# A two-layer encoder trunk on eight cores: lead in the state-space layer, projection order in the even layer, and where the squares of norms are added

### What is the reference?

```python
# even layer
proj = rmsnorm(h) @ e_w_in                        # 1024 -> 4 x 512: a_u, a_v, b_a, b_g
out_a = gelu(a_u) * (W_masked @ layernorm(gelu(a_v)) + b)        # 128-position blocks
out_b = silu(layernorm(causal_conv31(b_a * sigmoid(b_g)) + cb))
h = h + concat(out_a, out_b) @ e_w_out
# odd layer, between the two attention + feed-forward pairs
u = rmsnorm(h) @ o_w_in                           # 1024 -> 512
x_t = a * x_{t-1} + B u_t                         # complex diagonal, 32 groups x 64 states
y = Re(C x_t) + d_skip * u                        # d_skip * u is the direct path
o = gelu(y) @ o_w_out                             # 512 -> 2048
h = h + o[:, :1024] * sigmoid(o[:, 1024:])
# after each of the two layers
h = h + softmax(q k^T / 16) v @ wo                # 4 heads, 256 memory tokens
h = h + (silu(n @ wg) * (n @ wu)) @ wd            # n = rmsnorm(h), 1024 -> 2816 -> 1024
# at the end: rmsnorm(h)
```

### What does the change do?

1. Odd layer: state input and scan run two tiles ahead of the output (bu(i+2) after y(i)). The direct path moves into the output's matmuls: per block of 128, two matmuls with a diagonal matrix (the high and the low bf16 part of d_skip), in place of a scaled copy on ScalarE and an addition on VectorE. Gelu now reads the output from PSUM, and the shuffle back brings its bf16 result. The shuffled input gets three buffers, the state two, the gates three, the residual four; the output projection may use all eight banks. Sums for later norms stand elsewhere, and the scores, softmax and turning of the first attention tiles move into the last odd tiles.
2. Even layer: the a_u projection and the next norm's sums stand ahead of the output projection of the tile before, and ScalarE's gelu of a_u follows the squares.
3. Norms of F0 and F1 (tiles 1 to 7), the first of L1 and the eight final ones: GpSimd adds the eight squares one after the other, and TensorE does one matmul instead of eight.

```diff
 def pe_even(self, pe, i):
...
-        if i > 0:
-            self.pe_even_out(pe, i - 1)
-        self.pe_sums(pe, ("L0", i + 1) if i + 1 < NT else ("C0", 0), range(8))
         if i == 0:
             pe.wait_ge(self.wi_in[3].s, self.wi_in[3]["all"])
         for fc in range(4):
             self.group(pe, ("au", i, fc), "a", lambda dc: self.l0_wi[:, 3, dc, fc * 128:(fc + 1) * 128], lambda dc: xn[:, dc, :], 8)
+        self.pe_sums(pe, ("L0", i + 1) if i + 1 < NT else ("C0", 0), range(8))
+        if i > 0:
+            self.pe_even_out(pe, i - 1)
...
+    def pe_presum(self, pe, key):
+        pe.wait_ge(self.G.s, self.G[("pre",) + key + (7,)])
+        pb = self.open(pe, ("rms",) + key, "a")
+        pe.matmul(pb, self.ones_bf[:], self.sq[:, 3, :], start=True, stop=True).then_inc(self.P.up(("sqr",) + key + (7,)))
+
+    def pool_presum(self, g, key):
+        V, A, G = self.V, self.A, self.G
+        b = BEFORE[key]
+        acc = self.rstd[:]
+        g.wait_ge(V.s, V[("fin", b[1], 7) if b[0] == "FN" else ("xn",) + b + (7,)])
+        for dc in range(1, 8):
+            g.wait_ge(A.s, A[("sq",) + key + (dc,)])
+            if dc > 1:
+                g.wait_ge(G.s, G[("pre",) + key + (dc - 1,)])
+            o = self.sq[:, 3, :] if dc == 7 else acc
+            g.tensor_tensor(o, self.sq[:, 0, :] if dc == 1 else acc, self.sq[:, dc % 4, :], ALU.add).then_inc(G.up(("pre",) + key + (dc,)))
...
 def pe_gate_up(self, pe, li, u, nxt):
-        n0, n1 = (12, 14) if li == 0 else (16, 18)
+        at = 14 if li == 0 else 19
...
-            if li == 1 and u > 0 and hc in (4, 6):
-                self.pe_sums(pe, ("FN", u - 1), range(0, 4) if hc == 4 else range(4, 8))
-            if nxt is not None and hc in (n0, n1):
-                self.pe_sums(pe, nxt, range(0, 4) if hc == n0 else range(4, 8))
+            if li == 1 and u > 0 and hc == 6:
+                self.pe_presum(pe, ("FN", u - 1))
+            if nxt is not None and hc == at:
+                self.pe_presum(pe, nxt)
...
 def pe_odd(self, pe):
...
-        self.pe_u(pe, 1)
+        self.pe_u(pe, 2)
+        self.pe_bu(pe, 1)
         for i in range(NT):
             self.pe_y(pe, i)
-            if i + 1 < NT:
-                self.pe_bu(pe, i + 1)
+            if i + 2 < NT:
+                self.pe_bu(pe, i + 2)
             if i == 0:
-                self.pe_sums(pe, ("L1", 2), range(8), LOW)
-            if i + 2 < NT:
-                self.pe_u(pe, i + 2)
-            if i == NT - 1:
+                self.pe_sums(pe, ("L1", 3), range(8), LOW)
+            elif i + 3 < NT:
+                self.pe_u(pe, i + 3)
+            if i == NT - 2:
                 for b in range(4):
                     self.pe_scores(pe, 1, 0, b)
+            if i == NT - 1:
+                self.pe_ahead(pe, 1, 0)
             self.pe_odd_out(pe, i)
...
 def pe_y(self, pe, i):
...
                 pe.matmul(o, m(self.kab[:, 0, q]), us[:, q, :], start=True, stop=False)
+                for k2 in range(2):
+                    pe.matmul(o, self.dd[:, k2, q, :], us[:, q, :], start=False, stop=False)
...
 def act_odd(self, a):
...
-                a.activation(self.yev[:, 4 * k:4 * k + 4, :], self.bank_of(("y", i, k)).rearrange("p (j n) -> p j n", j=4), AF.Copy).then_inc(A.up(("ev", "y", i, k)))
+                a.activation(self.gys[:, 4 * k:4 * k + 4, :], self.bank_of(("y", i, k)).rearrange("p (j n) -> p j n", j=4), AF.Gelu).then_inc(A.up(("ev", "y", i, k)))
...
 def dve_odd(self, v):
...
+            if i + 1 < NT:
+                self.dve_back(v, i + 1, 0)
...
-            v.wait_ge(self.yb_in.s, self.yb_in[i])
-            for cc in range(4):
-                y = self.yb[:, cc, :]
-                v.tensor_tensor(y, y, self.du[i % 2][:, cc, :], ALU.add).then_inc(V.up(("yd", i, cc)))
-            if i < last:
-                self.dve_scan(v, i + 1, i)
+            if i + 1 < NT:
+                self.dve_back(v, i + 1, 1)
             if i + 2 < NT:
+                self.dve_rotate(v, i + 2)
+                self.dve_scans(v, i + 2, i)
...
```

More of the change, by code:

```diff
@@ L34 @@
 BEFORE = {k: (NORMS[n - 1] if n else None) for n, k in enumerate(NORMS)}
+PRE = [(ps, i) for ps in ("F0", "F1") for i in range(1, NT)] + [("L1", 0)] + [("FN", i) for i in range(NT)]
 GAIN = {"L0": G_E, "C0": G_CA, "F0": G_FFN, "L1": G_O, "C1": G_CA + 8, "F1": G_FFN + 8, "FN": G_FIN}
@@ L45, in slot @@
     if ps == "C1":
[L46 to L51, removed]
+        return (1, 0, 3)[i % 3]
+    if ps == "L1" and i == 1:
+        return 2
+    return (i + 1) % 2
 class Sig:
@@ L151, in build @@
             self.ca = []
-            for li, (o, pt, q) in enumerate(((88, 141, 137), (0, 132, 144))):
+            for li, (o, pt, q) in enumerate(((88, 141, 137), (0, 132, 148))):
                 self.ca.append((at("cm%d" % li, [128, 8, 1024], BF16, o), at("cvw%d" % li, [128, 8, 1024], BF16, o + 16),
@@ L163, in build @@
             self.w1 = at("w1", [128, 64, 128], BF16, 8)
[L164 to L168, removed]
+            self.rot = at("rot", [128, 3, 1024], F32, 24)
+            self.t = [at("t%d" % k, [128, 1024], F32, 36 + 4 * k) for k in range(4)]
+            self.u16 = at("u16", [128, 4, T], BF16, 52)
+            self.ush = [at("ush%d" % k, [128, 16, 128], BF16, 56 + 4 * k) for k in range(3)]
+            self.xs = [at("xs0", [128, 2, 16, 64], BF16, 68), at("xs1", [128, 2, 16, 64], BF16, 136)]
             self.w2 = at("w2", [128, 2, 16, 8, 32], BF16, 88)
             self.l1_wo = at("l1_wo", [128, 4, 2048], BF16, 104)
[L171 to L175, removed]
+            self.kab = at("kab", [128, 2, 16, 4, 32], BF16, 120)
+            self.dd = at("dd", [128, 2, 16, 128], BF16, 128)
+            self.gys = at("gys", [128, 16, 128], BF16, 140)
+            self.gy = at("gy", [128, 4, T], BF16, 144)
+            self.gate = [self.scr[:, 0, :], self.scr[:, 1, :], at("scr2", [128, T], F32, 152)[:]]
             self.ring = [at("ring0", [128, 8, 1024], BF16, 154), at("ring1", [128, 8, 1024], BF16, 170), at("ring2", [128, 8, 1024], BF16, 72)]
@@ L205, in build @@
             self.G = self.sig("pool_out")
-            self.xin = [[self.sig("x_in%d%d" % (s, c)) for c in range(4)] for s in range(3)]
-            self.xst = [[self.sig("x_st%d%d" % (s, c)) for c in range(4)] for s in range(3)]
+            self.xin = [[self.sig("x_in%d%d" % (s, c)) for c in range(4)] for s in range(4)]
+            self.xst = [[self.sig("x_st%d%d" % (s, c)) for c in range(4)] for s in range(4)]
             self.rin = [self.sig("r_in%d" % c) for c in range(4)]
@@ L211, in build @@
             self.bs_in = self.sig("bs_in")
-            self.ush_in = [self.sig("ush_in%d" % k) for k in range(2)]
-            self.yb_in = self.sig("yb_in")
+            self.ush_in = [self.sig("ush_in%d" % k) for k in range(3)]
+            self.gy_in = self.sig("gy_in")
             self.consts_in = self.sig("consts_in")
@@ L360, in sync @@
                 self.load_x(sp, "F1", u + 2, ("F1", u))
-        for s in range(2):
+        for u in (NT - 2, NT - 1):
+            s = slot("F1", u)
             for c in range(4):
-                sp.wait_ge(self.xst[s][c].s, self.xst[s][c]["F1", NT - 2 + s])
+                sp.wait_ge(self.xst[s][c].s, self.xst[s][c]["F1", u])
     def load_r(self, sp, i):
@@ L377, in sync_odd @@
         P, V, A, G = self.P, self.V, self.A, self.G
-        self.send_u(sp, 1)
-        self.load_x(sp, "L1", 2, ("F0", NT - 1))
-        self.load_x(sp, "L1", 3, ("L1", 0))
+        self.load_x(sp, "L1", 3, ("F0", NT - 1))
+        self.send_u(sp, 2)
         self.load_r(sp, 0)
+        self.load_x(sp, "L1", 4, ("L1", 2))
         for i in range(NT):
             sp.wait_ge(A.s, A["ev", "y", i, 3])
-            self.unshuffle(sp, self.yb, self.yev, self.yb_in, i)
-            if i + 2 < NT:
[L386 to L389, removed]
+            if i > 0:
+                sp.wait_ge(P.s, P["gg", i - 1, 7])
+            self.unshuffle(sp, self.gy, self.gys, self.gy_in, i)
+            if 0 < i and i + 3 < NT:
+                self.send_u(sp, i + 3)
+            if i + 3 < NT:
+                nxt = ("L1", i + 5) if i + 5 < NT else ("C1", i + 5 - NT)
+                self.load_x(sp, nxt[0], nxt[1], ("L1", i + 3))
+            if i + 1 == NT:
+                self.load_x(sp, "C1", 2, None)
             for c in range(4):
@@ L392, in sync_odd @@
                 sp.dma_start(out=self.res_d[i][:, 2 * c:2 * c + 2, :], in_=self.xC[:, 2 * c:2 * c + 2, :]).then_inc(self.rst[c].up(("L1", i), 16), 16)
+            if i == 0:
+                self.send_u(sp, 3)
             if i + 1 < NT:
                 self.load_r(sp, i + 1)
-        for c in range(4):
-            sp.wait_ge(self.rst[c].s, self.rst[c]["L1", NT - 1])
-        self.load_x(sp, "C1", 2, None)
     def send_u(self, sp, i):
         P, A = self.P, self.A
[L401 to L404, removed]
+        sp.wait_ge(A.s, A["ev", "u", i, 3])
+        if i >= 3:
+            sp.wait_ge(P.s, P["y", i - 3, 3])
```

(164 more changed lines are left out.)

165 lines of the change are left out of this document (67 added, 98 removed).

### Where does the old version spend its time?

The page is one execution under the profiler, slowest core; times in us unless marked ns, Lnnn a source line. Parts: engine busy times, 40 slices in busy tenths (PEclk is TensorE's granted clock), DMA queues, the critical chain, the costliest instruction groups (busy, mean ns, idle before and its releaser), DMA issues.

```text
span 3765.7 us, 49200 instructions; the slowest of 8 cores (3715.0 to 3765.7 us)
## 1 busy us (share of the span) xinstructions
PE 3295.8 (88%) x17160; PEld 1598.4 (42%) x17160; DVE 1423.5 (38%) x2390; ACT 1198.0 (32%) x2346; POOL 239.3 (6%) x190
## 2 busy tenths in 40 slices
PE   2428989978999999999998678758999999999998
PEld 1204544534444444444444344424444444444443
DVE  3604444545642212222214466745652222222222
ACT  1234554544531221112211334434532322223221
POOL 2030000000000000000000122311000000000000
PEclk9668999989999999999998788879999999999999
DMA  7770424247753111110113645546662110111101
GB/s 142 150 211 18 101 63 106 59 116 168 190 143 74 31 40 45 45 40 17 34 45 110 183 133 152 149 120 162 177 171 56 45 45 1 45 45 45 45 1 45
DMA packets 149133, 336.11 MB, mean 89 GB/s; under 512 B 66208, under 2 KB 82720, under 8 KB 141600
## 3 DMA queue, kind: packets, MB, share of 16 engines
q1 hardware_dynamic: 141120, 256.90, 22.7%
q0 software_dynamic: 7776, 76.06, 10.9%
HBM read 256.91 MB, written 115.87 MB: 99 GB/s over the span
## 4 chain that ended last, share of the span: by engine, by line
PE 70%; DVE 8%; DMA 8%; SPq 6%; ACT 4%; issue 3%; DVEq 0%; ACTq 0%; POOL 0%; POOLq 0%
PE ps L543 64%; SPq L272 4%; PE ps L535 2%; DMA scr_m<-stg 2%; PE ps L684 2%; DMA mask<-c_mask 1%; ACT sq L898 1%; ACT bsh L1032 1%; DVE scr L1561 1%; DMA yb<-yev 1%; DMA scr_vw<-stg 1%; PE ps L866 1%; PE ps L738 1%; DMA xB<-scr_res 1%; DMA scr_w<-w1r 1%
## 5 line engine op out<-in xcount | busy, mean ns | idle before, releaser
L543 PE MATMUL ps<-xn,wgu 128*128 128x512 bf16 x5632 | 1228.7, 379 | 3.2 <-DVE xn L1201 2.6
L543 PEld LDWEIGHTS ps<-xn,wgu 128*128 128x128 bf16 x5632 | 551.2, 98 | 670.8 <-issue 7.8
L1118 ACT ACTIVATE scr<-ps 128x512 f32<-128x512 f32 x352 | 210.0, 597 | 1311.0 <-PE ps L543 1310.3
L543 PE MATMUL ps<-hid,wdn 128*128 128x512 bf16 x2816 | 612.0, 379 | 0.0
L1506 DVE TENSOR_TENSOR hid<-scr,ps 128x512 bf16<-128x512 f32 x352 | 242.1, 688 | 975.3 <-PE ps L543 768.1
L543 PEld LDWEIGHTS ps<-hid,wdn 128*128 128x128 bf16 x2816 | 275.8, 98 | 332.6 <-issue 1.4
L543 PE MATMUL ps<-xn,l_wi 128*128 128x512 bf16 x1024 | 249.8, 403 | 23.1 <-DVE xn L1201 11.3
L543 PE MATMUL ps<-gy,l_wo 128*128 128x512 bf16 x512 | 150.6, 451 | 111.8 <-DVE scr L1561 66.5
L543 PE MATMUL ps<-cpt,cvw 128*128 128x512 bf16 x1024 | 233.5, 388 | 5.7 <-ACT cpt L1094 5.7
L543 PE MATMUL ps<-cm,xn 128*128 128x512 bf16 x1024 | 223.9, 379 | 0.0
L535 PE MATMUL ps<-sq,ones_bf 128*128 128x512 bf16 x448 | 134.9, 392 | 91.7 <-ACT sq L898 78.5
(11 more groups left out here) (259 smaller groups left out, 2792.0 us busy)
## 6 DMA issues: line engine op xcount, KB each, us to landing
xA<-scr_res SPq DMA_DIRECT2D x68, 512.0 KB, 6.9
xB<-scr_res SPq DMA_DIRECT2D x68, 512.0 KB, 7.7
scr_res<-xC SPq DMA_DIRECT2D x60, 512.0 KB, 4.1
xC<-scr_res SPq DMA_DIRECT2D x56, 512.0 KB, 8.6
scr_res<-xA SPq DMA_DIRECT2D x52, 512.0 KB, 4.3
scr_res<-xB SPq DMA_DIRECT2D x48, 512.0 KB, 4.0
wgu<-ffn_gu POOLq DMA_DIRECT2D x22, 1024.0 KB, 14.6
wdn<-ffn_dn POOLq DMA_DIRECT2D x8, 1408.0 KB, 30.6
```

The source lines that it names most:

```text
L543: i = pe.matmul(pb, lhs(k), rhs(k), start=k == 0, stop=k == n - 1)
L1118: a.activation(self.scr[:, hc % 2, :], self.bank_of(("ga", li, u, hc)), AF.Silu).then_inc(A.up(("ev", "ga", li, u, hc)))
```

### What were the times without the change?

| | us |
|---|---|
| median of three runs | 3756.33 |
| the profiled execution's own time | 3767.2 |
| its span (slowest core; cores 3715.0 to 3765.7) | 3765.7 |
| TensorE busy | 3295.8 (88%) |
| VectorE busy | 1423.5 (38%) |
| ScalarE busy | 1198.0 (32%) |
| GpSimd busy | 239.3 (6%) |

### What happened to the run time?

New time over old: 0.953, so faster.

The changed kernel takes 3572.44 and 3573.58 us; the kernel before takes 3741.8 and 3756.33 us. The ratio is 0.953, with a 95% interval of 0.9451 to 0.961.

The account below looks back on a forecast made before the run. The prediction took TensorE, busy 88% of the span, to bound the kernel. From 3756 us it took off 45 (even layer), 33 (norms) and 75 (odd layer) to reach 3603, and predicted 3605 us, range 3555 to 3660.

Parts of the forecast that it names:

- The odd layer's term: Odd layer: 8 to 10 us off over each of seven tiles and some more at both ends, taken as 75 us.
- TensorE's own work was about 45 us a tile: Odd layer: TensorE's own work per tile, before the direct path's matmuls are added, out of a tile of 56.1 us.
- both ends: Start and end of the odd layer: some more gain, as softmax and turning start earlier; no separate size given.
- The direct path's cost: Odd layer: the diagonal adds 32 matmuls of 128 columns per tile, an estimated 1.7 us, double at the low clock.
- The step that TensorE becomes the limit: Odd layer: TensorE limits a tile at 46 to 48 us, above VectorE's floor near 39 us.
- The even layer's term: Even layer: 7 us of projection matmuls ahead of the 7.4 us wait for the shifted branch take 45 us off.
- The norms' term: 23 norms: eight matmuls become one, 35 us of TensorE; only the last norm is exposed, some 2 us; net 33 us.
- The fear that GpSimd's additions come too late: All 23 norms expose their 14 us, costing 317 against 153 won, about 3920 us; any slower result had 0.03.

### Why the prediction came close and where its sum was off

The forecast was 3605 us, about 150 us less than before, and the kernel took 3573 us, 183 us less. The direction and all three causes were right; the three terms were 45, 75 and 33 us, and they measured about 54, 108 and 26 us (mean of the cores).

**Main cause.** The odd layer gives most of the gain, because two tiles of lead open a loop. Before, the output of a tile, its shuffle, an addition on VectorE, and the rotation, scan and back-rotation of the next tile followed one another, and only then could the next output be made; a tile took 56.1 us while TensorE was busy for 44.4 us and VectorE for 37.3 (one tile of the kernel before; the columns are stretch, length, then TensorE, weight load, VectorE, ScalarE and GpSimd busy, granted clock, DMA share, GB/s):

```profile
2157.70:2213.77 56.07, 44.41 (x265) 24.93 (x264) 37.34 (x47) 22.62 (x37) 16.46 (x8) 0.85 0.50 141
```

With the direct path on TensorE and one tile of lead the layer's stage took 450.9 us; with two tiles of lead it takes 376.1, and before the change it took 473.5. So about 75 of the 97 us come from the lead, and the other 22.6 from the rest of the layer's edits together. The lead needs its companions: with two tiles of lead but the output projection back on four banks the stage took 393.1 us, 17 us more. Nothing was run with two tiles of lead and the direct path still on VectorE, so what moving the path gives under the lead was not measured.

**The odd layer's term was mis-sized: 75 us forecast, about 108 measured.** The difference is made of -97.4 us in the layer, -21.4 in the attention behind it and about 11 us for a later first output (5.6 more in the stage before, in which the sums save 5.5). The step that failed is "TensorE's own work was about 45 us a tile", to which the direct path was added for a floor of 46 to 48 us. That work was read from a trace in which TensorE waited for the gates in the middle of its output projection, and it was inflated by those waits. This is TensorE's timeline of one output projection before (start, us, operation; in brackets the idle time before it and what ended it):

```profile
2183.18 5.07 PE L543 MATMUL ps<-gy,l_wo 128*128 128x512 bf16 x16 [2.50 <-ACT du L1145]
2194.05 6.44 PE L543 MATMUL ps<-gy,l_wo 128*128 128x512 bf16 x16 [5.80 <-DVE scr L1561]
2200.91 1.89 PE L543 MATMUL ps<-gy,l_wo 128*128 128x512 bf16 x8 [0.42 <-DVE scr L1561]
2202.98 1.89 PE L543 MATMUL ps<-gy,l_wo 128*128 128x512 bf16 x8 [0.18 <-DVE scr L1561]
2206.34 1.89 PE L543 MATMUL ps<-gy,l_wo 128*128 128x512 bf16 x8 [1.47 <-DVE scr L1561]
2208.40 1.89 PE L543 MATMUL ps<-gy,l_wo 128*128 128x512 bf16 x8 [0.18 <-DVE scr L1561]
```

And this is one after:

```profile
2209.65 9.01 PE L588 MATMUL ps<-xn,l_wi 128*128 128x512 bf16 x32
2218.49 13.98 PE L588 MATMUL ps<-gy,l_wo 128*128 128x512 bf16 x64
2233.32 1.02 PE L561 MATMUL ps<-sq,ones_bf 128*128 128x512 bf16 x4 [0.85 <-DVE scr L1644]
```

The same 64 matmuls count as 19.1 us busy before (5.07 + 6.44 + 4 x 1.89) and 14.0 us after. Sixteen of them took 6.44 us behind a wait of 5.8 us, where an even run takes 16 x 0.218 = 3.5 us: the granted clock over those sixteen was 0.55, so TensorE ran for most of them at 1.2 GHz instead of 2.4, and over the whole projection after it was 1.00. The granted clock of a whole tile rose from 0.85 to 0.88. So a tile's own work, forecast at 46 to 48 us with the direct path, was 42.2 us, less than the 44.4 without it before, and the middle tiles came to about 44.7 us, 11.4 less than before, where 8 to 10 had been forecast. From the first output to the last the layer is 427.6 - 345.9 = 81.7 us shorter; 44.8 of them lie in the four steps from the second output to the sixth and 25.3 in the last step between two outputs, where the lead leaves TensorE no state input to do and its waits fell from 26.8 to 1.0 us (mean of the cores). The other 26 us or so lie behind the last output, less what the later first output costs; softmax and turning of the first attention tiles now lie inside the odd layer there, but no run put them back alone. For both ends the forecast had left 5 to 19 us.

**The direct path's cost** was forecast at 1.7 us a tile, and without its matmuls the outputs took 5.9 us in place of 7.6, and the middle tiles came 1.6 us sooner. The step that TensorE becomes the limit is borne out by that.

**The even layer's term was right in kind and small: 45 forecast, 54 measured.** With the old order put back, alone, the stage returned from 528.1 to 581.6 us. The 7.4 us that TensorE waited per tile for the shifted branch are gone, but short new waits came (12.4 us for the next tile's gated halves and, on the core of the profile, 8.5 us for one fill of the convolution's input). Added up as the mean of the cores, TensorE's idle time in the stage fell from 82.3 to 40.5 us, 42 less, near the 45 of the forecast; the other 13 us are time in which it works, 487.6 us in place of 500.2 for the same matmuls. Most of what it had lost there stands behind the old wait:

```profile
432.41 1.87 PE L543 MATMUL ps<-ga,l_wo 128*128 128x512 bf16 x4 [7.47 <-DMA bs<-bsh]
434.06 1.56 PE L543 MATMUL ps<-bs,l_wo 128*128 128x512 bf16 x4
435.46 1.03 PE L543 MATMUL ps<-ga,l_wo 128*128 128x512 bf16 x4
```

In this stretch of TensorE's timeline before, the first four matmuls after the wait took 1.87 us and the next four 1.56, where four at the full clock take 1.03 us; the eight cost 435.46 - 432.41 = 3.05 us in place of 1.73, an estimated 9 us over the seven waits. The granted clock over these eight was 0.55 and over the next 4.8 us 1.00; over 290 to 820 us it was 0.94 before and 0.97 after. The forecast priced a wait at its length alone, and the waits of 5.8 and 7.5 us shown here cost their length and the slow matmuls behind them. (Behind the waits of 0.2 to 1.5 us in the odd tile above, the matmuls ran at the full clock.) The page "TensorE: Matmul & The Clock Gate" of the Trainium skill, in its part on the clock gate, has the idle array at 1.2 GHz and the busy one at 2.4 GHz; the stretches at a granted clock of 0.5 and 1.00 in these traces, with matmuls 0.43 and 0.22 us apart, agree with that.

**The norms' term was a little large: 33 forecast, about 26 measured.** With the sums back on TensorE the second feed-forward took 20.7 us longer, as 98 matmuls of 0.218 us should, and the first only 5.5 us longer where 12 had been counted. The work saved is there in every later tile (1.5 us each); most of the missing part is a wait in the first tile of that feed-forward, where the squares that GpSimd adds up now stand early, wait for the load of the next tile and hold up ScalarE's gates, so that TensorE waits 1.3 to 8.9 us on every core. The forecast had no term for that; whether the squares could stand later was not run. The fear that GpSimd's additions come too late did not come true: TensorE waited for them once, for 3.2 us, at the very last norm, where 2 had been forecast. They took 1.16 us each, not the 1.97 us of the forecast.

### What carries over to other kernels?

When no engine is full and every tile costs the same, look for the loop that closes from one tile to the next, and buy it open with lead (a second state buffer, a third input buffer) before shaving operations. Price a wait of TensorE like those of 5.8 and 7.5 us here at its length and the half-speed matmuls behind it, and take the work that remains without the wait from a stretch that has none. Sums that TensorE makes with a matrix of ones can go to an idle GpSimd if a whole feed-forward stands between their inputs and their use; look also at what the moved inputs, here ScalarE's squares, have to wait for in their new place.

### What was not expected of the hardware?

The same kind of GpSimd addition (512 columns, two operands in SBUF) ran at different speeds. These are the groups of the additions for norms and of the residual additions in the kernel after (count, then shortest, median and longest ns, first and last start):

```profile
L580 POOL TENSOR_TENSOR rstd<-rstd,sq x115: 1152/1156/1159, 1099.6 to 3552.8; 128x512 f32<-128x512 f32 x115
```

```profile
L511 POOL TENSOR_TENSOR xC<-xC,scr x64: 1255/1270/3261, 2072.2 to 2407.5; 128x512 f32<-128x512 f32 x64
```

In the feed-forward, where VectorE's operations read one operand from PSUM, all take 1152 to 1159 ns. In the odd layer, where VectorE multiplies and scans with two operands in SBUF, they take up to 3261 ns, and before the change their median was 2114 ns. The page "SBUF — State Buffer" of the Trainium skill, in "SBUF: two separate sides", says that VectorE and GpSimd share one port pair and that an operation of VectorE with two SBUF inputs and one of GpSimd shut each other out. The traces agree with it when the residual additions of all eight cores are sorted by what VectorE did beside them. Before the change the 120 additions that met no operation of VectorE, or only ones that read PSUM, took 1.25 to 1.28 us, and the 56 that began during a scan took 3.10 to 3.12 us. It works in the other direction too: a scan of 1024 columns took 2.28 to 2.29 us in every tile before, where none began while an addition was running; after the change 95 of 128 did, and their median is 3.21 us, while the other 33 took 2.26 to 2.29. The additions that were running when a scan began kept their 1.26 to 1.28 us. So the one that starts first runs at its usual speed and the other waits; no run changed this alone.
